# Two mixture-of-experts phases on one core: a fixed first expert pair, its weights loaded beside the routing, and the gate row applied at PSUM eviction

## The chip, the cores and the metric

One core of a Trainium2 chip runs the whole program. TensorE (PE) multiplies matrices into PSUM, VectorE (DVE) and ScalarE (ACT) do elementwise work, GpSimd (POOL) issues indirect gathers, SyncE (SP) issues most DMAs. The metric is the device time of one execution in microseconds (us); lower is better. All data is float32.

## The reference, cut to what matters

The program is two transformer-like blocks in a row over 1024 tokens of width 1024; each ends in a mixture of experts with 32 experts of inner width 512. The change touches only the expert parts, which compute, for both blocks alike:

```python
t   = modulate(rmsnorm(x), shift, scale)                 # 1024 x 1024
grp = argmax(t @ w_rg + b_rg)                            # 1 of 4 groups
j   = top_2(experts of that group, from t @ w_re + b_re) # 2 of 8 experts
y_e = (silu(t @ w_gate[e]) * (t @ w_up[e])) @ w_down[e]  # for its two experts
y   = sum over the two experts of gate * y_e
x   = x + g2 * y                                         # g2: one row of 1024 values
out = rmsnorm(x, final_w)
```

Which tokens go to which expert depends on the data, so the kernel sorts tokens by expert at run time.

## The kernel before, in words

`moe_phase` runs twice, once per block, and each time in three parts; each part is a block of its own, at whose end the engines meet.

**The front** (line 163 on) handles 8 tiles of 128 tokens. SP loads the 8 tiles of x into `X`; ACT's queue loads the parameter rows (`srow`, `nrow`, `shrow`, semaphore `s_par`) and the small router weights (`s_wr`). For each tile ACT squares and sums, DVE computes the reciprocal root, scales the tile into `xs` (line 276) and adds the shift row (lines 272 and 279); SP stores the tile to the DRAM array `xr` (line 168); PE transposes it and multiplies it with the router weights. `xs` has a slot for each of the 8 tiles. DVE goes through the tiles in order, and each engine's instructions are issued in the order written.

After the last tile DVE computes the routing in a long chain of small instructions (lines 282 to 394), each waiting for the one before (`link`). It counts the tokens of each expert and cuts them into blocks: *big* blocks of up to 128 rows, and at most one *small* block of up to 64 rows for what is left. A rest of over 64 tokens becomes a big block, so an expert with 64 tokens or fewer has one small block. `nbig` and `nsml` hold the numbers of blocks per expert (lines 324 to 329). A *pair* is one slot for a big block and one for a small block, 192 rows in all; small blocks that outnumber the big ones also go into big slots. The number of pairs is the larger of the number of big blocks and half of all blocks, rounded up. DVE then makes two tables: `blk` (which experts pair i uses, and the number of pairs) and `slot_tok` (which token stands in each row), and SP stores both to DRAM (lines 171 and 173).

**The pairs** (`expert_pairs`, line 482 on) are a hardware loop on each engine, whose bounds are read from `blk`. Per pair SP loads twelve weight pieces of 1 MB: `w_a[0..3]` (gate and up of the big block's expert), `w_b[0..3]` (the same of the small block's), then `w_a[4..5]` and `w_b[4..5]` (down). There is one buffer for each piece; SP loads a piece of the next pair when PE has used that of this pair (`s_used`). All of SP's DMAs go through one queue. POOL loads the list of tokens of a block (`idx_a`, `idx_b`, line 562) and gathers the rows with it from `xr` (`x_a`, `x_b`, line 565), one pair ahead. PE transposes the rows (lines 645, 588 and 598), multiplies (lines 607, 617, 628 and 639), and DVE copies the results `ps_y` and `ps_b` from PSUM (lines 737 and 740) to `y_a` and `y_b`, which ACT's queue stores to `yrows`.

**The combine** (line 415 on): POOL gathers each token's two rows from `yrows` (lines 423 and 425), at most four tiles ahead of DVE; per tile ACT multiplies the first with its gate, DVE adds the gated second (line 444), multiplies with the row `g2row` (line 446), adds to `X` (line 447), and the final norm follows (lines 451 to 454), with ACT's square and root between. SP loads `g2row` and `frow` ahead of the loop and stores the tiles.

Of the kernel before, what the change touches and what calls it, by code (L numbers as in the profile page):

```python
# [5 lines left out]
P = 128  # L6
D = 1024
# [30 lines left out]
def moe_phase(nc, tag, x_in, mod, norm_w, w_rg, b_rg, w_re, b_re, w_gate, w_up, w_down, final_w, x_out, yrows, pool_dma):  # L38
# [14 lines left out]
    with ExitStack() as ctx:  # L53
# [14 lines left out]
        junk = sb("junk", [P, D])  # L68


        with ExitStack() as c2:
# [6 lines left out]
            xs = sb2("xs", [P, T, D])  # L78
# [36 lines left out]
            cnt = sb2("cnt", [P, NE])  # L115
            nbig, nsml = sb2("nbig", [P, NE]), sb2("nsml", [P, NE])
# [41 lines left out]
            s_st = sem("st")  # L158

            with nc.Block() as block:  # L160
                @block.sync
                def _(sp):
                    for t in range(T):
                        sp.dma_start(X[:, t, :], x_t[t]).then_inc(s_x[t], 16)

                    for t in range(T):
                        sp.wait_ge(s_xs, t + 1)
                        sp.dma_start(xr_t[t], xs[:, t, :]).then_inc(s_st, 16)

                    sp.wait_ge(s_blk, 1)  # L170
                    sp.dma_start(blk_dram.rearrange("o (i k) -> (o i) k", k=4), ids[0:NPAIR, :]).then_inc(s_st, 16)
                    sp.wait_ge(s_blk, 2)
                    sp.dma_start(slot_tok.rearrange("(a b) o -> a (b o)", b=SB), tab[:, :]).then_inc(s_st, 16)
                    sp.wait_ge(s_st, 16 * (T + 2))
# [50 lines left out]
                def _(pe):  # L225
                    pe.wait_ge(s_const, 7)
                    pe.wait_ge(s_wrc, 2)
                    for t in range(T + 1):
                        if t < T:
                            pe.wait_ge(s_xs, t + 1)  # L230
                            if t >= 2:
                                pe.wait_ge(s_xT, t - 1)
                            for j in range(J):
                                last = nc.tensor.transpose(ps_t[:, t % 2, j, :], xs[:, t, j::J], ident[:, :])
                            last.then_inc(s_tr, 1)
# [17 lines left out]
                def _(v):  # L253
# [13 lines left out]
                    for t in range(T):  # L267
                        v.wait_ge(s_sq, t + 1)
                        nc.vector.tensor_scalar(ss[:, t:t + 1], ss[:, t:t + 1], 1.0 / D, EPS, ALU.mult, ALU.add).then_inc(s_var, 1)
                        if t >= 1:  # L270
                            v.wait_ge(s_xm, t)
                            nc.vector.tensor_tensor(xs[:, t - 1, :], xs[:, t - 1, :], shrow[:, :], ALU.add).then_inc(s_xs, 1)
# [3 lines left out]
                        nc.vector.scalar_tensor_tensor(out=xs[:, t, :], in0=X[:, t, :], scalar=rstd[:, t:t + 1],  # L276
                                                       in1=srow[:, :], op0=ALU.mult, op1=ALU.mult).then_inc(s_xm, 1)
                    v.wait_ge(s_xm, T)
                    nc.vector.tensor_tensor(xs[:, T - 1, :], xs[:, T - 1, :], shrow[:, :], ALU.add).then_inc(s_xs, 1)
# [44 lines left out]
                    link(nc.vector.tensor_scalar(nbig[:, :], cnt[:, :], float(SB), None, ALU.is_gt))  # L324
                    for k in range(1, SEQ // P):
                        link(nc.vector.scalar_tensor_tensor(out=nbig[:, :], in0=cnt[:, :], scalar=float(P * k + SB),
                                                            in1=nbig[:, :], op0=ALU.is_gt, op1=ALU.add))
                    link(nc.vector.tensor_scalar(thr[:, :], nbig[:, :], float(P), None, ALU.mult))
                    link(nc.vector.tensor_tensor(nsml[:, :], cnt[:, :], thr[:, :], ALU.is_gt))
                    for n_, end, st in ((nbig, bend, bst), (nsml, send, sst)):  # L330
# [65 lines left out]
        expert_pairs(nc, tag, (w_gate, w_up, w_down), xr_dram, slot_tok, blk_dram, yrows, ident, s_idx, s_xb, sem)  # L396

        with ExitStack() as c2:
# [6 lines left out]
            g2row = sb2("g2row", [P, D])  # L405
# [10 lines left out]
            with nc.Block() as block:  # L416
# [12 lines left out]
                def _(v):  # L429
# [7 lines left out]
                    v.wait_ge(s_row, 32)  # L437
                    for t in range(T + 1):
                        if t < T:
# [6 lines left out]
                            link(nc.vector.tensor_tensor(a, a, g2row[:, :], ALU.mult))  # L446
# [26 lines left out]
                def _(sp):  # L473
                    sp.dma_start(g2row[:, :], mod[5 * D:6 * D].partition_broadcast(P)).then_inc(s_row, 16)
# [7 lines left out]
def expert_pairs(nc, tag, weights, xr_dram, slot_tok, blk_dram, yrows, ident, s_idx, s_xb, sem):  # L482

    w_gate, w_up, w_down = weights
    NE, NF = w_gate.shape[0], w_gate.shape[2]
# [4 lines left out]
    with ExitStack() as ctx:  # L490
# [6 lines left out]
        w_a = [sb(f"wa{p}", [P, WF]) for p in range(6)]  # L497
        w_b = [sb(f"wb{p}", [P, WF]) for p in range(6)]
# [6 lines left out]
        y_a, y_b = sb("yra", [P, D]), sb("yrb", [P, NF])  # L505
        ps_x = ps("ps_x", [P, J, P])
# [5 lines left out]
        s_wa = [sem(f"wa{p}") for p in range(6)]  # L512
        s_wb = [sem(f"wb{p}") for p in range(6)]
# [4 lines left out]
        s_ya, s_yb, s_sta, s_stb, s_one = (sem(k) for k in ("yca", "ycb", "sta", "stb", "one"))  # L518

        g_dram, u_dram = (w.rearrange("e (p j) f -> e p (j f)", j=J) for w in (w_gate, w_up))  # L520
        d_dram = w_down.rearrange("e (h p c) d -> e h p (c d)", h=2, c=2)
# [3 lines left out]
        def pairs(eng):  # L525
            return eng.value_load(blk_dram[0:1, 2:3], min_val=1, max_val=NPAIR)

        def piece(e, p):
            return (g_dram, u_dram)[p // 2][e][:, p % 2 * WF:(p % 2 + 1) * WF] if p < 4 else d_dram[e][p - 4]

        with nc.Block() as block:
            @block.sync
            def _(sp):
                n = pairs(sp)
                sp.sem_inc(s_used, 12)
                with sp.Fori(0, n) as i:
# [147 lines left out]
            def _(act):  # L684
                n = pairs(act)
                act.sem_inc(s_sila, 1)
# [21 lines left out]
            def _(v):  # L708
                n = pairs(v)
                for s in (s_hida, s_hidb, s_hta, s_htb, s_hTb, s_ya, s_yb):  # L710
                    v.sem_inc(s, 1)

# [7 lines left out]
                with v.Fori(0, n) as i:  # L720
# [16 lines left out]
                    nc.vector.tensor_copy(y_a[:, :], ps_y[:, :]).then_inc(s_ya, 1)  # L737
                    v.wait_ge(s_used, 12 * i + 24)
                    v.wait_ge(s_stb, 32 * i + 32)
                    nc.vector.tensor_copy(y_b[:, :], ps_b[:, :, :].rearrange("p a f -> p (a f)")).then_inc(s_yb, 1)  # L740
# [2373 lines left out]
```

## Time and profile before

| | us |
|---|---|
| timed runs, median of 3 | 3217.04 (3213.65 to 3218.8) |
| the profiled execution | 3201.59 |
| its span, first to last instruction | 3200.0 |
| PE / DVE / ACT / POOL busy in the span | 2692.3 / 1265.3 / 642.6 / 235.2 |
| first expert phase: front, routing, handover, pairs, combine | 974 to 1761 |
| second expert phase, the same | 2448 to 3200 |

The shares of busy time are averages over stages that differ. The stages of the expert phases are read one by one from the table by stretches and the timelines. A time of a DMA "to landing" is counted from its issue to the moment when its semaphore says that all has arrived.

### The profile page before, as it was taken

To read this page: it belongs to the slowest core of one execution; us is meant where nothing else is said; L and a number is where in the kernel's file an instruction comes from. 1 tells how busy PE (TensorE), PEld (TensorE's weight loads), DVE (VectorE), ACT (ScalarE), POOL (GpSimd) and SP (SyncE) were. 2 spreads that over 40 slices of the span, in tenths; PEclk is the share of its full clock that TensorE was granted. 3 is DMA by queue.
4 is the path that set the end of the run, shared out by engine and by line. 5 is a ranking of instruction groups with operands and counts; after the bars stand their busy time and mean duration, and the time that the engine had idled before them with its cause. 6 is when DMAs were issued, how large, how long until landed. Compare 5 with 4: busy or idle time off the path is not lost. (4 is left out here: it accounts for less than half of the span.)

```text
span 3200.0 us, 35537 instructions
## 1 busy us (share of the span) xinstructions
PE 2692.3 (84%) x13358; PEld 1793.9 (56%) x13358; DVE 1265.3 (40%) x1878; ACT 642.6 (20%) x1025; POOL 235.2 (7%) x246
## 2 busy tenths in 40 slices
PE   4999987877794699999992698897976399999992
PEld 2888866752673345445441587786765245445441
DVE  4666217865525211111115555672443411111115
ACT  3322314541302000000002421243121000000002
POOL 0000000000000100000002121111000000000002
PEclk6999998998896799999996799899998599999996
DMA  6742235779523799999995415443644499999995
GB/s 232 261 149 70 82 111 177 232 253 421 207 86 134 313 407 411 412 409 412 412 406 184 119 47 112 80 124 132 211 168 166 160 406 412 409 407 410 411 406 189
DMA packets 294549, 812.03 MB, mean 254 GB/s; under 512 B 38428, under 2 KB 160824, under 8 KB 232240
## 3 DMA queue, kind: packets, MB, share of 16 engines
q1 hardware_dynamic: 246680, 700.08, 58.6%
q10 hardware_dynamic: 32504, 64.66, 5.6%
q0 software_dynamic: 15264, 45.92, 4.1%
q8 instruction: 67, 1.10, 0.1%
q14 instruction: 34, 0.28, 0.0%
HBM read 692.65 MB, written 117.91 MB: 253 GB/s over the span
## 5 line engine op out<-in xcount | busy, mean ns | idle before, releaser
L628 PE MATMUL m_ps_y<-m_wa,m_hTa 128*128 128x512 f32 x560 | 255.5, 599 | 0.0
L607 PE MATMUL m_ps_ga<-m_wa,m_xTa 128*128 128x512 f32 x560 | 254.2, 608 | 0.0
L617 PE MATMUL m_ps_b<-m_wb,m_xTb 128*64 128x256 f32 x2240 | 249.5, 381 | 0.0
L607 PE MATMUL m_ps_ua<-m_wa,m_xTa 128*128 128x512 f32 x560 | 246.0, 592 | 0.0
L1057 PE MATMUL xp_acc<-xp_xh,xp_wh 128*128 128x512 f32 (+3 forms) x600 | 222.3, 371 | 0.0
L1059 PE MATMUL xp_acc<-xp_xh,xp_wl 128*128 128x512 f32 (+3 forms) x600 | 220.4, 367 | 0.0
L1058 PE MATMUL xp_acc<-xp_xl,xp_wh 128*128 128x512 f32 (+3 forms) x600 | 220.3, 367 | 0.0
L617 PEld LDWEIGHTS m_ps_b<-m_wb,m_xTb 128*64 128x64 f32 x2240 | 157.8, 137 | 102.2 <-issue 26.5
L724 DVE TENSOR_TENSOR m_hida<-m_ps_ua,m_sila 128x512 f32<-128x512 f32 x35 | 24.2, 691 | 471.0 <-PE m_ps_ua L607 471.0
L693 ACT ACT_TABLE_LOAD x35 | 44.9, 1283 | 793.5 <-PE m_ps_ga L607 793.5
L2291 PE MATMUL xq_acc<-xq_xh,xq_wh 128*128 128x512 f32 x448 | 181.5, 405 | 10.4 <-DVE xq_xl L2713 5.3
L607 PEld LDWEIGHTS m_ps_ua<-m_wa,m_xTa 128*128 128x128 f32 x560 | 106.6, 190 | 133.7 <-issue 133.7
L2292 PE MATMUL xq_acc<-xq_xl,xq_wh 128*128 128x512 f32 x448 | 178.2, 398 | 0.0
L2293 PE MATMUL xq_acc<-xq_xh,xq_wl 128*128 128x512 f32 x448 | 178.0, 397 | 0.0
L607 PEld LDWEIGHTS m_ps_ga<-m_wa,m_xTa 128*128 128x128 f32 x560 | 105.4, 193 | 122.3 <-issue 119.8
L628 PEld LDWEIGHTS m_ps_y<-m_wa,m_hTa 128*128 128x128 f32 x560 | 101.2, 191 | 103.0 <-issue 100.3
L639 PE MATMUL m_ps_b<-m_wb,m_hTb 128*64 128x512 f32 x560 | 127.9, 599 | 0.0
L1057 PEld LDWEIGHTS xp_acc<-xp_xh,xp_wh 128*128 128x128 f32 (+1 forms) x600 | 112.1, 187 | 20.3 <-issue 0.6
L1058 PEld LDWEIGHTS xp_acc<-xp_xl,xp_wh 128*128 128x128 f32 (+1 forms) x600 | 112.2, 187 | 19.7
L1059 PEld LDWEIGHTS xp_acc<-xp_xh,xp_wl 128*128 128x128 f32 (+1 forms) x600 | 111.8, 186 | 19.8
L726 DVE COPY m_hTa<-m_ps_h 128x512 f32<-128x512 f32 x35 | 24.2, 691 | 243.3 <-PE m_ps_h L666 243.3
L2281 POOL TENSOR_TENSOR xq_wl<-xq_raw,xq_wh 128x1024 fp32r<-128x1024 f32 (+1 forms) x32 | 78.6, 2457 | 373.4 <-ACT xq_wh L2276 373.4
(531 smaller groups left out, 4286.5 us busy)
## 6 DMA issues: line engine op xcount, KB each, us to landing
m_wa<-in_w_dram SPq DMA_DIRECT2D x102, 1024.0 KB, 15.1
m_wb<-in_w_dram SPq DMA_DIRECT2D x102, 1024.0 KB, 17.0
m_wa<-in_w_eg_dram SPq DMA_DIRECT2D x36, 1024.0 KB, 15.0
m_wa<-in_w_eu_dram SPq DMA_DIRECT2D x36, 1024.0 KB, 13.2
m_wb<-in_w_eg_dram SPq DMA_DIRECT2D x36, 1024.0 KB, 12.8
m_wb<-in_w_eu_dram SPq DMA_DIRECT2D x36, 1024.0 KB, 16.1
m_wa<-in_w_ed_dram SPq DMA_DIRECT2D x36, 1024.0 KB, 15.6
m_wb<-in_w_ed_dram SPq DMA_DIRECT2D x36, 1024.0 KB, 17.6
```

What stands on the lines that cost most here:

```text
L607: last = nc.tensor.matmul(out[:, :], xT_a[:, j, :], w[:, k, :], start=(j == 0), stop=(j == J - 1))
L617: last = nc.tensor.matmul(ps_b[c * SB:(c + 1) * SB, p // 2, :], xT_b[:, j, :], w[:, k, c * HF:(c + 1) * HF], start=(j == 0), stop=(j == J ...
L628: last = nc.tensor.matmul(ps_y[:, d * NF:(d + 1) * NF], hT_a[:, k, :], w[:, c, d * NF:(d + 1) * NF], start=(k == 0), stop=(k == JF - 1))
L639: last = nc.tensor.matmul(ps_b[d * SB:(d + 1) * SB, :, :], hT_b[:, c, h * SB:(h + 1) * SB], w[:, c, d * NF:(d + 1) * NF], start=(k == 0), ...
L693: nc.scalar.activation(sil_a[:, :], ps_ga[:, :], ACT.Silu).then_inc(s_sila, 1)
L1057: nc.tensor.matmul(o, h, xh[:, j, a:a + w], start=(j == 0), stop=False)
L1058: nc.tensor.matmul(o, h, xl[:, j, a:a + w], start=False, stop=False)
L1059: last = nc.tensor.matmul(o, l, xh[:, j, a:a + w], start=False, stop=(j == J - 1))
L2281: nc.gpsimd.tensor_tensor(wl[:, n % 2, 0:k, :], raw[:, n % 2, 0:k, :], wh[:, n % 2, 0:k, :].bitcast(F32), ALU.subtract).then_inc(s_lo, 1)
L2291: nc.tensor.matmul(o, wh[:, n % 2, j, :], x_h[:, j, tok], start=(j == 0), stop=False)
L2292: nc.tensor.matmul(o, wh[:, n % 2, j, :], x_l[:, j, tok], start=False, stop=False)
L2293: last = nc.tensor.matmul(o, wl[:, n % 2, j, :], x_h[:, j, tok], start=False, stop=(j == k - 1))
```

## The change

1. The weight buffers and their semaphores move from `expert_pairs` to `moe_phase`. SP's queue in the front issues the twelve loads of the first pair, for expert 0 as the big block and expert 1 as the small one, after the parameter rows and router weights have landed and before the stores of `xs`. SP's loop over the pairs starts at 1.
2. `xs` has 4 slots instead of 8. DVE's scaling of tile t waits, from tile 4 on, until tile t - 4 has been transposed and its store has landed (one semaphore per slot).
3. The routing makes sure that the first big block belongs to expert 0 (at least one, and no small block) and the first small one to expert 1 (always one).
4. `g2row` and its multiply leave the combine. The row is loaded on ACT's queue at the start of the pairs as `g2a` and, folded in two halves, `g2b`; the two copies from PSUM become multiplies with it. DVE waits for these loads before its first copy.

```diff
-            xs = sb2("xs", [P, T, D])
+            RXS = 4
+            xs = sb2("xs", [P, RXS, D])
...
                     for t in range(T):
                         sp.dma_start(X[:, t, :], x_t[t]).then_inc(s_x[t], 16)
+                    sp.wait_ge(s_par, 48)
+                    sp.wait_ge(s_wr, 32)
+                    for w, s_w, ps in ((w_a, s_wa, range(4)), (w_b, s_wb, range(4)), (w_a, s_wa, (4, 5)), (w_b, s_wb, (4, 5))):
+                        for p in ps:
+                            sp.dma_start(w[p][:, :], piece(0 if w is w_a else 1, p)).then_inc(s_w[p], 16)
                     for t in range(T):
                         sp.wait_ge(s_xs, t + 1)
-                        sp.dma_start(xr_t[t], xs[:, t, :]).then_inc(s_st, 16)
+                        sp.dma_start(xr_t[t], xs[:, t % RXS, :]).then_inc(s_sr[t % RXS], 16)
...
                         v.wait_ge(s_rstd, t + 1)
-                        nc.vector.scalar_tensor_tensor(out=xs[:, t, :], in0=X[:, t, :], scalar=rstd[:, t:t + 1],
+                        if t >= RXS:
+                            v.wait_ge(s_tr, t - RXS + 1)
+                            v.wait_ge(s_sr[t % RXS], 16 * (t // RXS))
+                        nc.vector.scalar_tensor_tensor(out=xs[:, t % RXS, :], in0=X[:, t, :], scalar=rstd[:, t:t + 1],
...
-                    link(nc.vector.tensor_scalar(nbig[:, :], cnt[:, :], float(SB), None, ALU.is_gt))
+                    nc.vector.tensor_scalar(cntb[:, 0:1], cnt[:, 0:1], float(SB), None, ALU.add)
+                    link(nc.vector.tensor_copy(cntb[:, 1:NE], cnt[:, 1:NE]))
+                    link(nc.vector.tensor_scalar(nbig[:, :], cntb[:, :], float(SB), None, ALU.is_gt))
+                    link(nc.vector.memset(nbig[:, 0:1], 1.0))
...
                     link(nc.vector.tensor_tensor(nsml[:, :], cnt[:, :], thr[:, :], ALU.is_gt))
+                    link(nc.vector.memset(nsml[:, 1:2], 1.0))
...
-                    v.wait_ge(s_row, 32)
+                    v.wait_ge(s_row, 16)
...
-                            link(nc.vector.tensor_tensor(a, a, g2row[:, :], ALU.mult))
...
-                    sp.dma_start(g2row[:, :], mod[5 * D:6 * D].partition_broadcast(P)).then_inc(s_row, 16)
...
-                with sp.Fori(0, n) as i:
+                with sp.Fori(1, n) as i:
...
                 n = pairs(act)
+                act.dma_start(g2a[:, :], g2.partition_broadcast(P)).then_inc(s_g2, 16)
+                for d in range(2):
+                    act.dma_start(g2b[d * SB:(d + 1) * SB, :], g2[d * NF:(d + 1) * NF].partition_broadcast(SB)).then_inc(s_g2, 16)
...
+                v.wait_ge(s_g2, 48)
...
-                    nc.vector.tensor_copy(y_a[:, :], ps_y[:, :]).then_inc(s_ya, 1)
+                    nc.vector.tensor_tensor(y_a[:, :], ps_y[:, :], g2a[:, :], ALU.mult).then_inc(s_ya, 1)
...
-                    nc.vector.tensor_copy(y_b[:, :], ps_b[:, :, :].rearrange("p a f -> p (a f)")).then_inc(s_yb, 1)
+                    nc.vector.tensor_tensor(y_b[:, :], ps_b[:, :, :].rearrange("p a f -> p (a f)"), g2b[:, :], ALU.mult).then_inc(s_yb, 1)
```

## Rows read from the trace of the kernel before

**Rows 1.** By stretches: us; busy (xcount) PE, PEld, DVE, ACT, POOL; clock; DMA share; GB/s
```profile
974.00:1013.00 39.00, 19.89 (x163) 19.86 (x163) 22.61 (x35) 16.64 (x31) 2.03 (x9) 0.71 0.68 252
...
1050.00:1078.30 28.30, 2.95 (x16) 2.53 (x16) 1.29 (x2) 0.00 (x0) 4.04 (x6) 0.50 0.74 282
1078.30:1700.00 621.70, 621.53 (x2702) 310.09 (x2700) 105.88 (x145) 40.74 (x54) 54.45 (x71) 1.00 0.99 398
```

**Rows 2.** Timeline of ACT (start, duration): first and last of 18, first phase
```profile
1087.50 1.28 ACT L693 ACT_TABLE_LOAD   x1 [64.23 <-PE m_ps_ga L607]
...
1672.58 1.28 ACT L693 ACT_TABLE_LOAD   x1 [20.16 <-PE m_ps_ga L607]
```

**Rows 3.** DMA issues: count, KB each, us to landing; `in_w_dram`: second phase
```profile
m_wa<-in_w_dram SPq DMA_DIRECT2D x102, 1024.0 KB, 15.1
```

**Rows 4.** Timeline of the fronts, first phase (three rows) and second
```profile
992.17 0.50 POOL L193 COPY m_wr<-m_wrg 128x32 f32<-128x32 f32 x1 [16.76 <-DMA m_wre<-in_w_re_dram]
...
1001.23 1.28 DVE L276 SCALAR_TENSOR_TENSOR m_xs<-m_X,m_rstd,m_srow 128x1024 f32<-128x1024 f32 x1
...
1003.88 1.28 DVE L276 SCALAR_TENSOR_TENSOR m_xs<-m_X,m_rstd,m_srow 128x1024 f32<-128x1024 f32 x1
...
2466.11 0.54 POOL L193 COPY m_wr<-m_wrg 128x32 f32<-128x32 f32 x1 [16.96 <-DMA m_wre<-in_w_router_expert_dram]
...
2475.21 1.29 DVE L276 SCALAR_TENSOR_TENSOR m_xs<-m_X,m_rstd,m_srow 128x1024 f32<-128x1024 f32 x1
```

**Rows 5.** The program's first load (issued at 0.9), and the stretch 16 to 20
```profile
mod_ring<-in_w_mod_dram SPq DMA_DIRECT2D x1, 1024.0 KB, 5.0
...
16.00:20.00 4.00, 2.02 (x16) 0.15 (x16) 0.00 (x0) 0.00 (x0) 0.00 (x0) 1.00 1.01 428
```

**Rows 6.** Landings of the first pair's first load (issued 1056.0) and last (1069.3)
```profile
m_wa<-in_w_eg_dram SPq DMA_DIRECT2D x1, 1024.0 KB, 5.1
...
m_wb<-in_w_ed_dram SPq DMA_DIRECT2D x1, 1024.0 KB, 27.4
```

**Rows 7.** Timeline of the handover, first phase
```profile
1054.38 0.76 POOL L562 DMA_DIRECT2D m_idxa<-m_slot_tok  x1 [61.37 <-issue]
...
1057.69 1.02 POOL L565 DMA_INDIRECT m_xa<-m_xr,m_idxa  x1 [2.55 <-DMA m_idxa<-m_slot_tok]
...
1068.70 0.92 POOL L565 DMA_INDIRECT m_xb<-m_xr,m_idxb  x1 [9.40 <-DMA m_idxb<-m_slot_tok]
...
1078.36 9.02 PE L607 MATMUL m_ps_ga<-m_wa,m_xTa 128*128 128x512 f32 x16
```

**Rows 8.** Landings: handover (1057, 1068), combine (1721, 1703.8, 1703.1)
```profile
m_xa<-m_xr,m_idxa POOLq DMA_INDIRECT x1, 9.2
...
m_xb<-m_xr,m_idxb POOLq DMA_INDIRECT x1, 8.3
...
m_ya<-yrows,m_pos POOLq DMA_INDIRECT x1, 4.6
...
m_ya<-yrows,m_pos POOLq DMA_INDIRECT x1, 6.9
...
m_g2row<-mod SPq DMA_DIRECT2D x1, 512.0 KB, 3.4
```

**Rows 9.** Timeline of DVE in the combine, first phase
```profile
1723.79 1.23 DVE L446 TENSOR_TENSOR m_ya<-m_ya,m_g2row 128x1024 f32<-128x1024 f32 x1
...
1729.32 1.23 DVE L446 TENSOR_TENSOR m_ya<-m_ya,m_g2row 128x1024 f32<-128x1024 f32 x1
1730.58 1.23 DVE L447 TENSOR_TENSOR m_X<-m_X,m_ya 128x1024 f32<-128x1024 f32 x1
```

**Rows 10.** Costliest groups: count | busy us, mean ns of one | idle before
```profile
L724 DVE TENSOR_TENSOR m_hida<-m_ps_ua,m_sila 128x512 f32<-128x512 f32 x35 | 24.2, 691 | 471.0 <-PE m_ps_ua L607 471.0
...
L726 DVE COPY m_hTa<-m_ps_h 128x512 f32<-128x512 f32 x35 | 24.2, 691 | 243.3 <-PE m_ps_h L666 243.3
```

**Rows 11.** Timeline of the routing chain, one small instruction
```profile
1030.21 0.19 DVE L329 TENSOR_TENSOR m_nsml<-m_cnt,m_thr 128x32 f32<-128x32 f32 x1
```

## The prediction before the run

> **What bounds the kernel now.** The profile was read from the stage table down. Cut into stretches [rows 1], the first expert phase shows three kinds of time: a front of 39 us (norm, router logits) in which no engine is full; a handover of 28 us between the routing tables and the first expert matmul, with TensorE 2.95 us busy and the DMA engines at 0.74; and the pair loop, 622 us, in which TensorE is busy 621.5 us at full clock while DMA moves 398 GB/s. Loop: the gate activation of the first pair and that of the 18th lie 585.1 us apart, 17 periods of 34.42 us [rows 2]. That is TensorE's own pace from the very first pair on; no pair, the first included, waited for weights. So loading 12.6 MB earlier shortens no pair; it can only shorten the handover. The second phase repeats this with 17 pairs (102 pieces at 6 a pair) [rows 3].
>
> Next came the timeline of the front, because the change puts new work there. DVE scales one tile every 2.65 us, tile 4 at 1001.23 and tile 5 at 1003.88, and the small router weights are down at 992.17 (POOL copies them then) [rows 4]. Last, the timeline of the combine, whose chain is DVE alone: one tile every 5.53 us (1723.79 to 1729.32) [rows 9].
>
> **The change part by part** (per phase; a plus is time added)
>
> *Weights ahead of the stores: the front.* SP now waits for the parameter rows and the router weights, issues twelve loads of 1 MB, and only then the stores of the scaled tiles. The tile buffer shrinks from 8 slots to 4, so DVE's scaling of tile 4 now waits until the store of tile 0 has landed. That store stands behind twelve loads on SP's queue. What a queue does with that is seen in the handover of before: the first of twelve loads landed 5.1 us after its issue, the last one 27.4 us after its own, although that was issued 13 us later than the first [rows 6]: they land one after the other. With nothing else moving, the first 1 MB on that queue takes 5.0 us and the stream then runs at 428 GB/s [rows 5], so 2.45 us per further MB and 1.22 us for a 0.5 MB store. Store 0 lands at 992.17 + 5.0 + 11 x 2.45 + 1.22 = 1025.3; tile 4 was due at 1001.23: +24.1. In the second phase 2466.11 + 33.2 = 2499.3 against 2475.21: +24.1 [rows 4]. Stores 1 to 3 follow 1.2 us apart, faster than DVE's 2.65, so only the first one is waited for. Behind the waiting instruction stand the last four tiles, and with them the transposes, the logits and the whole routing chain; nothing there has slack, since DVE starts a tile every 2.65 us with no idle between. Bounds: without the start-up (12.6 MB at 428, plus the store) 30.6 us after 992.17, +21.6; at the loop's 398 GB/s 35.3 us, +26.3. I take +24.1, from the row of an undisturbed stream.
>
> The Trainium skill's page "DMA: Bandwidth & Descriptors", section "Queues, rings and completion order", says that each DMA engine takes a ring's descriptors in order, but also that completion need not be first in, first out for one issuing engine. By its first half the store waits as above; if the second half held for these transfers, the term would vanish (first rival). Rows 6 show the first. The same page's "Specifications" give about 358 GB/s of HBM per core; by that the term would be an estimated +29.6 and the total about 11 us more, but rows 5 measured 428.
>
> *The handover.* The weights no longer share it. Before, the gather of the 128 rows was sent at 1057.69 and took 9.2 us (1066.9); the list for the 64 rows came 1.8 us behind it, its gather was sent at 1068.70 and took 8.3; after the transposes the first expert matmul ran at 1078.36 [rows 7, 8]. Undisturbed, the nearest gather is the quickest of the combine, 4.6 us [rows 8]. Both at 4.6: -4.6 and -3.7, and of the 1.8 perhaps 0.7: -9.0. Bounds: the second gather is half the size (1.2 less) and the whole 1.8 goes: -11.3; both gathers as slow as the combine's first, 6.9 with others beside it [rows 8]: -2.3 - 1.4 = -3.7. What is late next is still the second gather, as all weights have long landed. The new loads of the gate row on ACT's queue (1 MB in three broadcasts) fall into the same microseconds, which is why I stay above the lower bound. DVE waits for them before its first copy, with every row copy queued behind; the same broadcast took 3.4 us in the combine [rows 8], and DVE's first copy is due some 10 us after POOL's first issue, so they cost nothing unless they land later than that.
>
> *Routing arithmetic.* Four more small DVE instructions, three of them waited for, 0.19 us by the nearest row [rows 11]: +0.6 (0.3 to 0.8). The blocks change kind, not number: by the reference's routing of the given inputs expert 0 has 23 and 53 tokens, so its small block becomes a big one, and expert 1 has 28 and 31, one small block already. 35 blocks and 33 blocks stay 18 and 17 pairs.
>
> *Rows leaving PSUM.* A copy becomes a multiply with an SBUF row: 0 us. At 128x512 from PSUM, multiply and copy both take 691 ns [rows 10], and in the loop DVE is busy 105.9 of 621.7 us under TensorE [rows 1]. If that cover were gone, a tenth more on three times 691 ns would be 0.2 us a pair, 7 us over 35 pairs. SP's loop starts at the second pair, whose pieces are asked for as before when TensorE has used the first pair's.
>
> *Combine.* Eight multiplies by the gate row leave a chain of DVE alone. From one to the next instruction that is 1.26 us (1729.32 to 1730.58) [rows 9]: 8 x 1.26 = -10.1. Tiles would then follow every 4.27 us; a gather of up to 7 us, sent three tiles ahead, is still early. The 0.5 MB row load that goes stood before the first gathers: at most 1.2 us at 428 GB/s, at least 0; I take 0.6. Together -10.7 (-10.1 to -11.3).
>
> *Sum.* +24.1 - 9.0 + 0.6 - 10.7 = +5.0 per phase, +10.0 in all: 3201.6 -> 3211.6 for the profiled execution. The timed median stands 15.4 us above that execution (3217.0), and I carry the difference over: **3227 us**. From the bounds: 21.6 - 11.3 + 0.3 - 11.3 = -0.7 and 26.3 - 3.7 + 0.8 - 10.1 = +13.3 per phase, so 3216 to 3244.
>
> **Rivals**
>
> *The store is not held back* (faster). If the stores pass the loads, or land beside them, the front keeps its pace and the rest remains: 2 x (0.6 - 9.0 - 10.7) = -38: 3179. For it: nothing in the code orders a store behind a load. Against it: the landings of rows 6. Chance 0.10.
>
> *The gains come out at their best* (no change). The list for the small block lands with the first gather, the half-size gather is quicker, and the combine's gathers start 1.2 us sooner: 24.1 + 0.6 - 11.3 - 11.3 = +2.1 per phase: 3221, under 0.2% (6.4 us, about what a measurement of this kernel can tell from no change). For it: 2.95 us of TensorE work in a 28 us handover leave room. Against it: the gate-row broadcasts in the same window. Chance 0.20.
>
> *The broadcasts take the weights' place* (slower by more). One place, the handover: if 1 MB of broadcasts makes the gathers take 6.9 us, it gives -3.7 only, and 24.1 + 0.6 - 3.7 - 10.7 = +10.3 per phase: 3238. It decides once the broadcasts are still moving when the first gather is sent. For it: both start when the loop's engines have read the pair count. Against it: 1 MB is 2.4 us of the stream, and the gather is sent 3.3 us after the first list load. Chance 0.15.
>
> *The weights stream slower than the undisturbed stream did* (slower by more): at the loop's 398 GB/s [rows 1] the front loses 26.3 instead of 24.1, 3231. The figure of the Trainium skill's page above would make it an estimated 3238. Against it: nothing else moves in that stretch but a few small rows. Chance 0.03.
>
> *The fixed pair adds a pair*, that is, the change does more than it says: +34.4 per phase [rows 2], 3261 if in one. Against it: the counts above. Chance 0.02.
>
> **How the numbers follow.** My forecast has 0.50. Faster: 0.10 and a tail of the second rival, 0.11. Within 0.2%: most of the second rival and a fifth of my own case, 0.25. Slower: 0.64. The range reaches from 3211 to 3242: the bounds, widened below by 5 us for the spread of the timed runs (3213.7 to 3218.8); it leaves out the fast rival, an added pair and thin tails, under 0.2.
>
> **What would show it.** In the profile after: DVE idle for some 24 us before the scaling of tile 4, ended by the store of tile 0, in both phases, and no transposes in that time; the twelve loads at 420 GB/s or more from the moment of the router weights; the first gather at under 6 us, and the first expert matmul some 15 us after the first list load instead of 24; pairs still 34.4 us; tiles of the combine 4.3 us apart. I am wrong if tile 4 starts much before 32 us after the router weights, if the gathers stay at 8 to 9 us, or if a pair's period moves.

## The result, and the profile after

The changed kernel takes 3237.64 us (median of 4 runs, 3233.84 to 3239.33) against 3216.18 for the kernel before in the same series (3213.65 to 3218.8): ratio 1.0081, 95% interval [1.0046, 1.0116] (the two medians alone give 1.0067, inside it). It is slower by 21.5 us where 10 were forecast. The profiled execution took 3236.40 us, its span is 3234.8: 34.8 more than the span of before. The two differences don't agree because executions of the kernel before fall in two groups some 17 us apart (3196 to 3206 and 3213 to 3221; of 84 executions, 42 are in each); its profile is of the lower group and the runs that were timed against this result are of the higher one.

The two profiles, cut at the same instructions, with the forecast per phase:

| stage | forecast | first phase, before to after | second phase, before to after |
|---|---|---|---|
| router weights to scaling of tile 4 | +24.1 | 9.06 to 36.19 (+27.1) | 9.10 to 34.36 (+25.3) |
| tile 4 to first sum of the router logits | 0 | 15.29 to 26.32 (+11.0) | 15.41 to 26.33 (+10.9) |
| routing chain to the tables | +0.6 | 33.20 to 33.74 (+0.5) | 33.20 to 33.74 (+0.5) |
| tables to first expert matmul | -9.0 | 28.64 to 19.74 (-8.9) | 27.58 to 20.75 (-6.8) |
| pairs, to the first gather of the combine | 0 | 625.40 to 625.74 (+0.3) | 591.69 to 590.47 (-1.2) |
| combine, to the last multiply of the final norm | -10.7 | 52.52 to 41.45 (-11.1) | 52.50 to 41.51 (-11.0) |
| sum | +5.0 | +19.1 | +17.7 |

All that lies outside the two expert phases is some 2 us shorter. Every row but the second came out within some 3 us of its forecast; the second was not in the forecast at all.

The timeline of the fronts in the kernel after answers [rows 4] (start, duration; in brackets the idle time before and what ended it; the first seven rows are of the first phase):

```profile
989.04 0.51 POOL L213 COPY m_wr<-m_wrg 128x32 f32<-128x32 f32 x1 [16.72 <-DMA m_wre<-in_w_re_dram]
989.06 0.81 SPq L182 DMA_DIRECT2D m_wa<-in_w_eg_dram  x2
...
995.20 3.34 SPq L182 DMA_DIRECT2D m_wb<-in_w_ed_dram  x2
995.45 1.28 DVE L300 SCALAR_TENSOR_TENSOR m_xs<-m_X,m_rstd,m_srow 128x1024 f32<-128x1024 f32 x1
998.59 37.63 SPq L186 DMA_DIRECT2D m_xr<-m_xs  x8
1025.23 1.28 DVE L300 SCALAR_TENSOR_TENSOR m_xs<-m_X,m_rstd,m_srow 128x1024 f32<-128x1024 f32 x1 [27.16 <-DMA m_xr<-m_xs]
...
1051.55 0.19 DVE L307 TENSOR_TENSOR m_L<-m_ps_l,m_br 128x32 f32<-128x32 f32 x1 [15.68 <-PE m_ps_l L259]
...
2517.61 1.28 DVE L300 SCALAR_TENSOR_TENSOR m_xs<-m_X,m_rstd,m_srow 128x1024 f32<-128x1024 f32 x1 [25.30 <-DMA m_xr<-m_xs]
```

SP asks for the twelve pieces as soon as the router weights are down (989.04) and issues the first store at 998.59. DVE scales tile 3 at 995.45 and then stands idle for 27.16 us until that store has landed. That is the wait of the forecast, ended by what the forecast named. What it did not hold is the row at 1051.55: DVE idles again, 15.68 us, this time for TensorE.

The landings of the first load, the last load and the first store on SP's queue (count, KB each, us from issue), to be set beside [rows 6]:

```profile
m_wa<-in_w_eg_dram SPq DMA_DIRECT2D x1, 1024.0 KB, 4.9
...
m_wb<-in_w_ed_dram SPq DMA_DIRECT2D x1, 1024.0 KB, 27.4
m_xr<-m_xs SPq DMA_DIRECT2D x1, 512.0 KB, 26.5
```

The store landed at 998.59 + 26.5 = 1025.1, and DVE went on at 1025.23.

The stretches of that front (us; busy and count of PE, PEld, DVE, ACT, POOL; granted clock; DMA share; GB/s) answer to [rows 1]; the last row is the loop:

```profile
989.00:996.00 7.00, 6.00 (x37) 5.92 (x38) 3.84 (x7) 3.81 (x6) 0.85 (x2) 0.67 0.84 318
996.00:1000.00 4.00, 4.00 (x39) 4.00 (x38) 2.07 (x4) 2.55 (x6) 0.00 (x0) 1.00 1.01 426
1000.00:1024.00 24.00, 0.93 (x9) 0.81 (x8) 0.00 (x0) 0.00 (x0) 0.00 (x0) 0.58 1.01 412
1028.00:1044.00 16.00, 16.00 (x78) 16.00 (x79) 7.65 (x10) 5.28 (x9) 0.00 (x0) 0.50 0.33 133
...
1105.30:1727.30 622.00, 621.58 (x2700) 309.55 (x2700) 106.03 (x145) 40.76 (x54) 54.37 (x71) 1.00 0.97 389
```

And TensorE's timeline after the wait:

```profile
1027.83 1.97 PE L254 MATMUL m_ps_t<-m_ident,m_xs 128*128 128x128 f32 x8 [26.90 <-DVE m_xs L293]
1029.59 3.47 PE L259 MATMUL m_ps_l<-m_wr,m_xT 128*128 128x36 f32 x16
1032.87 1.95 PE L254 MATMUL m_ps_t<-m_ident,m_xs 128*128 128x128 f32 x8
```

The opening of the front and the first router sum in the kernel before, to compare:

```profile
993.11 3.65 PE L234 MATMUL m_ps_t<-m_ident,m_xs 128*128 128x128 f32 x16 [25.76 <-POOL m_wr L194]
...
998.52 1.16 PE L234 MATMUL m_ps_t<-m_ident,m_xs 128*128 128x128 f32 x8
...
1016.52 0.19 DVE L282 TENSOR_TENSOR m_L<-m_ps_l,m_br 128x32 f32<-128x32 f32 x1 [4.79 <-PE m_ps_l L239]
```

In 996 to 1000 the engine of the changed kernel is at full clock (1.00, the 2.4 GHz level) and does 39 instructions. Then it has nothing to do for 26.90 us and the granted clock falls to 0.50 (1.2 GHz). When the tiles come back, it works without a gap, 16.00 of 16.00 us, and stays at 0.50: 78 instructions in 16 us, half the earlier rate; 8 transposes take 1.95 us, where the kernel before took 1.16. A tile now takes 1032.87 - 1027.83 = 5.04 us instead of 2.65, TensorE sets the pace of the last four tiles instead of DVE, and 15.3 us become 26.3. A busy share of 100% is no sign of speed here; the clock beside it and the count of instructions are.

The handover, against [rows 7], and below it the landings of its two gathers and its first list, against [rows 8]:

```profile
1089.94 0.76 POOL L578 DMA_DIRECT2D m_idxa<-m_slot_tok  x1 [100.06 <-issue]
1094.73 1.02 POOL L581 DMA_INDIRECT m_xa<-m_xr,m_idxa  x1 [4.03 <-DMA m_idxa<-m_slot_tok]
...
1100.05 0.92 POOL L581 DMA_INDIRECT m_xb<-m_xr,m_idxb  x1 [3.69 <-DMA m_idxb<-m_slot_tok]
...
1105.03 9.40 PE L623 MATMUL m_ps_ga<-m_wa,m_xTa 128*128 128x512 f32 x16
```

```profile
m_xa<-m_xr,m_idxa POOLq DMA_INDIRECT x1, 4.4
...
m_xb<-m_xr,m_idxb POOLq DMA_INDIRECT x1, 3.7
...
m_idxa<-m_slot_tok POOLq DMA_DIRECT2D x1, 0.5 KB, 3.9
```

First list to first expert matmul: 15.1 us instead of 24.0. The gathers gave more than forecast (4.8 and 4.6), and the first list load took part of it back: from its issue to the gather 4.79 us, against 3.31 in [rows 7].

The combine, against [rows 9], and the two instructions that take the rows out of PSUM (group by line; busy us, mean ns of one):

```profile
1750.25 1.28 DVE L472 SCALAR_TENSOR_TENSOR m_ya<-m_yc,m_gate,m_ya 128x1024 f32<-128x1024 f32 x1
...
1754.53 1.28 DVE L472 SCALAR_TENSOR_TENSOR m_ya<-m_yc,m_gate,m_ya 128x1024 f32<-128x1024 f32 x1
```

```profile
L757 DVE TENSOR_TENSOR m_yra<-m_ps_y,m_g2a 128x1024 f32<-128x1024 f32 x35 | 42.9, 1224 | 108.8 <-PE m_ps_y L644 108.8
...
L760 DVE TENSOR_TENSOR m_yrb<-m_ps_b,m_g2b 128x512 f32<-128x512 f32 x35 | 24.2, 692 | 82.9 <-PE m_ps_b L655 82.9
```

A tile every 4.28 us (5.53 before); the multiply out of PSUM costs what the copy did (1225 and 691 ns in the same view of before).

### The profile page after: what moved, and what is told of

The parts are those of the page before. It is cut to its first block and busy times, and to the rows that moved or that the text cites. A ratio compares the mean times of both kernels' runs of the same rounds, so it can differ in the third digit from the quotient of the medians.

```text
span 3234.8 us, 35461 instructions
## 1 busy us (share of the span) xinstructions
PE 2713.4 (84%) x13358; PEld 1813.7 (56%) x13358; DVE 1246.7 (39%) x1870; ACT 643.1 (20%) x1025; POOL 236.0 (7%) x246
## 5 line engine op out<-in xcount | busy, mean ns | idle before, releaser
L633 PEld LDWEIGHTS m_ps_b<-m_wb,m_xTb 128*64 128x64 f32 x2240 | 157.7, 137 | 102.3 <-issue 26.5
L2311 PE MATMUL xq_acc<-xq_xh,xq_wh 128*128 128x512 f32 x448 | 181.6, 405 | 10.7 <-DVE xq_xl L2733 5.6
L254 PE MATMUL m_ps_t<-m_ident,m_xs 128*128 128x128 f32 x128 | 27.4, 389 | 105.9 <-POOL m_wr L214 54.1
## 6 DMA issues: line engine op xcount, KB each, us to landing
m_wb<-in_w_dram SPq DMA_DIRECT2D x102, 1024.0 KB, 12.6
m_wb<-in_w_eu_dram SPq DMA_DIRECT2D x36, 1024.0 KB, 13.1
m_wb<-in_w_ed_dram SPq DMA_DIRECT2D x36, 1024.0 KB, 15.3
```

The costliest lines, as they stand in the source:

```text
L254: last = nc.tensor.transpose(ps_t[:, t % 2, j, :], xs[:, t % RXS, j::J], ident[:, :])
L633: last = nc.tensor.matmul(ps_b[c * SB:(c + 1) * SB, p // 2, :], xT_b[:, j, :], w[:, k, c * HF:(c + 1) * HF], start=(j == 0), stop=(j == J ...
L2311: nc.tensor.matmul(o, wh[:, n % 2, j, :], x_h[:, j, tok], start=(j == 0), stop=False)
```

## The experiments

The theory after the two traces: two costs stand against the gains, the store behind the loads, and TensorE's clock that falls in that wait. Rivals: that the longer second stage comes from something else (weights landing in SBUF beside TensorE's reads, the smaller tile buffer), and that the wait is a matter of bandwidth, not of one queue's order.

**The kernel before, unchanged.** No edit.

> The kernel before, unchanged, traced beside the others on one chip. Theory A (the timed gap of 21.5 us is smaller than the gap of 34.8 us between the two spans because the kernel before ran 15 us longer in its timed runs than in the execution that was traced, in a place that a trace can show): its span here is 3205 to 3217 and some stretch of an expert phase's front is longer than before, with TensorE at half its clock there. Rival B (the two traced executions are typical and the timed runs scatter): span 3200 plus or minus 3, front of 42.5 us from the loads to the first router sum in both phases. Ratio 1.000 in either case.

3210.81 us (3197.9 to 3220.4), ratio 1.0009 [0.9985, 1.0034]. The trace is of the lower group (span 3198.1) and has both fronts at full clock from tile 4 on, 15.29 and 15.37 us from tile 4 to the router sum. So this run alone did not show what the higher group is.

**The changed kernel again.** No edit.

> The changed kernel, unchanged, on the same chip. Expected by all theories: tile 4's scaling 36 us after the router weights, last four tiles 5.0 us each at half clock, ratio to the kernel before between 1.0065 and 1.011.

3235.17 us (3233.2 to 3240.3), ratio 1.0093 [1.0064, 1.0122]; 36.02 and 34.22 us to tile 4, 26.32 and 26.33 from there. The half clock after the wait is there in both traces and both phases, and the times form one group.

**Keeping TensorE at work in the wait.** Ahead of tile 4 it multiplies 56 times into a PSUM tile that nobody reads.

```diff
                         if t < T:
+                            if t == RXS:
+                                pe.wait_ge(s_par, 48)
+                                for k in range(56):
+                                    nc.tensor.matmul(ps_d[:, :], ident[:, :], shrow[:, 0:512], start=True, stop=True)
                             pe.wait_ge(s_xs, t + 1)
```

> The changed kernel with 56 idle multiplications (128 x 128 by 128 x 512, results unused) on TensorE in the time in which it would wait for tile 4. Theory A (TensorE lost its clock because it stood idle for 25 us in the wait; 11 us per phase of the loss are this): the last four tiles take 2.65 us each again, from tile 4's scaling to the first router sum 15.3 us instead of 26.3, 22 us less than the changed kernel in all, so about the time of the kernel before (ratio 0.999 to 1.004). Rival C (the slow matmuls come from something else than the idle time, such as the order of stores or the traffic): still 26 us, ratio as for the changed kernel.

3266.28 us (3260.9 to 3275.6), ratio 1.0189 [1.0158, 1.022]: a miss in size. One such multiplication is two records of 0.43 us, so the 56 took 48.3 us and ended some 23 us after the wait was over (first phase). The tiles behind them came every 2.65 us again.

**The same with 29.**

> As the run with 56 idle multiplications, but 29: each takes two records of 0.43 us (112 records took 48.3 us), so 56 ran 23 us past the end of the wait and 29 should end with it (24.8 us). Theory A (the clock fell because TensorE stood idle in the wait): the four last tiles take 2.65 us each, tile 4's scaling to the first router sum 15 to 16 us instead of 26.3 in both phases, timed 3211 to 3216 on a chip where the changed kernel takes 3235. Rival C (order or traffic): 26 us again, 3235.

3225.51 us (3222.8 to 3233.0), ratio 1.0059 [1.0036, 1.0082], some 10 us under the changed kernel; the expected 3211 to 3216 were missed, because only the first phase came out as expected. TensorE's timeline there, and two stretches, the wait and the tiles behind it:

```profile
1001.77 25.14 PE L254 MATMUL m_ps_d<-m_shrow,m_ident 128*128 128x512 f32 x58
1028.70 1.16 PE L259 MATMUL m_ps_t<-m_ident,m_xs 128*128 128x128 f32 x8 [1.79 <-DVE m_xs L298]
1029.69 1.87 PE L264 MATMUL m_ps_l<-m_wr,m_xT 128*128 128x36 f32 x16
1031.40 1.11 PE L259 MATMUL m_ps_t<-m_ident,m_xs 128*128 128x128 f32 x8
```

```profile
1004.00:1020.00 16.00, 16.00 (x39) 7.15 (x38) 0.00 (x0) 0.00 (x0) 0.00 (x0) 1.00 1.01 422
...
1028.00:1042.00 14.00, 12.64 (x112) 12.53 (x112) 9.06 (x15) 8.23 (x12) 0.00 (x0) 1.00 0.38 154
```

The wait is as long as before (36.07 us to tile 4), but 8 transposes take 1.16 us instead of 1.97 and a tile 2.70; tile 4 to the router sum is 15.27 us, where the kernel before had 15.29. That is the whole of the second term, taken away by idle work alone, with the loads, the buffer and the wait in place: the term is the clock. In the second phase TensorE was at half clock before the wait already, so the idle work began 6 us later after the router weights, ran past the end of the wait, and only 4.0 us came back. There the idle work also brought the clock up: 0.74 from 2487 to 2505, 1.00 from 2505 to 2516, and the four tiles behind it ran at 1.12 us for 8 transposes.

**The loads behind the stores.** The loop of twelve loads moves below the loop of stores, and SP's two waits ahead of it go.

```diff
-                    sp.wait_ge(s_par, 48)
-                    sp.wait_ge(s_wr, 32)
-                    (the loop of twelve loads)
                     for t in range(T):
                         sp.wait_ge(s_xs, t + 1)
                         sp.dma_start(xr_t[t], xs[:, t % RXS, :]).then_inc(s_sr[t % RXS], 16)
+                    (the loop of twelve loads)
```

> The changed kernel with SP's twelve loads issued after the eight stores instead of before them; all else kept. Theory A (the loss is the store of tile 0 behind 12.6 MB on one queue, and the cold clock that follows from it): no wait at tile 4, front 42.5 us as before, and the gains stay (handover 7 to 9, combine 11 per phase, routing -0.5): 18 to 19 us per phase less than the kernel before, 36 to 38 in all, ratio 0.988 to 0.990. Rival D (the loads themselves, wherever they stand, slow the front and the routing through shared DMA engines): front or routing longer by 5 us or more per phase, ratio over 0.992.

3176.99 us (3160.9 to 3182.0), ratio 0.989 [0.9856, 0.9925]. DVE's timeline, tile 4 and first router sum of the first phase, and the same sum of the second:

```profile
998.22 1.28 DVE L298 SCALAR_TENSOR_TENSOR m_xs<-m_X,m_rstd,m_srow 128x1024 f32<-128x1024 f32 x1
...
1013.51 0.19 DVE L305 TENSOR_TENSOR m_L<-m_ps_l,m_br 128x32 f32<-128x32 f32 x1 [4.78 <-PE m_ps_l L257]
...
2486.56 0.19 DVE L305 TENSOR_TENSOR m_L<-m_ps_l,m_br 128x32 f32<-128x32 f32 x1 [15.68 <-PE m_ps_l L257]
```

Tile 4 stands 9.09 us after the router weights, as before the change, with the tile buffer still at 4 slots: the smaller buffer by itself costs nothing. The handover is as short as in the changed kernel (14.75 and 14.79 us from the first list to the matmul), so the weights need no place ahead of the stores to be early enough. All gains stay and the wait is gone: some 58 us below the changed kernel of the same series. The second phase shows the clock by itself: no wait, and yet this front ran at 0.50, 32.32 us from tile 4 to the router sum. Four of the six runs took 3175 to 3182, the profiled one (3180.68) among them, two some 3161.

**The gate row alone**, in the kernel before: the row applied as the rows leave PSUM (with its three loads on ACT's queue at the start of the pairs), the multiply out of the combine, nothing else.

```diff
-                            link(nc.vector.tensor_tensor(a, a, g2row[:, :], ALU.mult))
...
-                    nc.vector.tensor_copy(y_a[:, :], ps_y[:, :]).then_inc(s_ya, 1)
+                    nc.vector.tensor_tensor(y_a[:, :], ps_y[:, :], g2a[:, :], ALU.mult).then_inc(s_ya, 1)
```

> The kernel before with the gate row moved to the evictions and the multiply taken out of the combine; nothing else of the change. Both theories: combine 41.5 us instead of 52.5 in both phases, pairs still 34.42 us, traced span 22 us under the kernel before's 3198 to 3200 where TensorE's clock is the same in both; it bounds what the three broadcasts cost in the handover, where the weights still load: 0 to 2 us more there.

3194.27 us (3176.5 to 3200.5), ratio 0.9938 [0.9907, 0.9968]. The combine takes 42.0 and 41.1 us (52.5 before), the pairs 626.1 and 591.6. The handover, 25.9 and 24.9 us, lies at or a little above that of before (24.0 and 23.0 in its first trace, 25.05 and 24.8 in its second): the three broadcasts there cost at most some 2 us. The profiled execution (span 3190.8) is 7 to 9 us below those of before and not 22, because its second front ran at half clock, 32.32 us from tile 4 to the router sum.

**The stores on ACT's queue**, the loads first on SP's as in the change.

```diff
-                        sp.dma_start(xr_t[t], xs[:, t % RXS, :]).then_inc(s_sr[t % RXS], 16)
...
+                            act.wait_ge(s_xs, u + 1)
+                            act.dma_start(xr_t[u], xs[:, u % RXS, :]).then_inc(s_sr[u % RXS], 16)
```

> The changed kernel with the eight stores of the scaled tiles on ACT's queue instead of SP's; the twelve loads keep their place on SP's queue, the buffer its 4 slots. Theory A (the wait is a matter of one queue's order): store 0 lands among the loads, tile 4's scaling 9 to 16 us after the router weights instead of 36, the clock mostly kept, 3170 to 3195 timed. Rival E (the wait is a matter of bandwidth: a store among 12.6 MB of loads waits for them on any queue): tile 4 still 30 us or more after the router weights.

3186.22 us (3174.9 to 3196.9), ratio 0.9922 [0.9899, 0.9944]. DVE's tiles 4 and 5 in the first phase, the landings of the stores of tiles 0, 1 and 3 (issued at 990.84, 996.77 and 1002.16), then two stretches of its front (columns as above):

```profile
1000.64 1.28 DVE L298 SCALAR_TENSOR_TENSOR m_xs<-m_X,m_rstd,m_srow 128x1024 f32<-128x1024 f32 x1
...
1005.09 1.28 DVE L298 SCALAR_TENSOR_TENSOR m_xs<-m_X,m_rstd,m_srow 128x1024 f32<-128x1024 f32 x1 [1.77 <-DMA m_xr<-m_xs]
```

```profile
m_xr<-m_xs ACTq DMA_DIRECT2D x1, 512.0 KB, 3.0
...
m_xr<-m_xs ACTq DMA_DIRECT2D x1, 512.0 KB, 8.2
...
m_xr<-m_xs ACTq DMA_DIRECT2D x1, 512.0 KB, 10.2
```

```profile
1000.00:1004.00 4.00, 4.00 (x37) 4.00 (x37) 3.25 (x6) 3.55 (x6) 0.00 (x0) 1.00 0.99 396
...
1016.00:1020.00 4.00, 4.00 (x21) 4.00 (x21) 0.00 (x0) 1.61 (x2) 0.00 (x0) 0.50 1.02 424
```

Tile 4 starts 9.09 us after the router weights in both phases. By itself this does not decide against bandwidth: the store that it waits for left ACT's queue 0.7 us ahead of the first load (991.57) and had landed before the stream was under way, not among the loads as expected. The stores of tiles 1 to 3 decide it. They were issued among the same 12.6 MB of loads and landed after 8.2 to 10.2 us; in the changed kernel, behind the loads on one queue, the same three took 25.6, 24.6 and 23.7 us. So the long wait was the order of one queue, not bandwidth. But beside the stream a store still takes 8 to 13 us, tiles 5 to 7 of the first phase each wait 1 to 2 us for one, and after a gap of 1.51 us before tile 5's transposes TensorE fell to 0.50 as well: 24.41 us from tile 4 to the sum. The clock had been expected to be mostly kept. (In the second phase it was at 0.50 throughout, 32.30.)

**Six loads ahead of the stores, six behind.** The list of the change is cut after `w_b[1]`.

```diff
-                    (twelve loads)
+                    first(w_a, s_wa, range(4)); first(w_b, s_wb, range(2))
                     (the stores)
+                    first(w_b, s_wb, range(2, 4)); first(w_a, s_wa, (4, 5)); first(w_b, s_wb, (4, 5))
```

> The changed kernel with six of the twelve loads ahead of the stores and six behind them. One queue's order (theory): the wait of tile 4 is shorter by six loads, 6 x 2.45 = 14.7 us: tile 4 some 21.5 us after the router weights instead of 36.2. A start-up cost of the stream or anything fixed (rival): the wait shrinks by clearly less than 14.7. TensorE's clock: with an idle time of some 12 us instead of 27, if it still falls, tile 4 to the first router sum stays at 26.3 and the time is 3237 - 29 = 3208; if 12 us are short enough, 15.3 and 3186. Handover as in the changed kernel (the later six loads land within the routing), 14.8 from the list load to the first expert matmul.

3209.6 us (3207.5 to 3214.1), ratio 0.9995 [0.9978, 1.0012]. DVE's timeline at tile 4 of the first phase; then stretches of TensorE's wait and of the work after it:

```profile
1014.55 1.28 DVE L307 SCALAR_TENSOR_TENSOR m_xs<-m_X,m_rstd,m_srow 128x1024 f32<-128x1024 f32 x1 [12.51 <-DMA m_xr<-m_xs]
```

```profile
1005.00:1009.00 4.00, 0.00 (x0) 0.00 (x0) 0.00 (x0) 0.00 (x0) 0.00 (x0) 0.86 1.01 369
1009.00:1013.00 4.00, 0.00 (x0) 0.00 (x0) 0.00 (x0) 0.00 (x0) 0.00 (x0) 0.50 0.96 342
...
1033.00:1037.00 4.00, 4.00 (x21) 4.00 (x20) 0.00 (x0) 2.31 (x2) 0.00 (x0) 0.50 1.01 426
```

Tile 4 starts 21.55 and 20.16 us after the router weights, 14.6 and 14.2 less than with twelve: 2.4 us a load, as [rows 5] say. The clock term did not shrink with the wait: 26.32 us in both phases, and the time is that of the forecast for a clock that still falls (3208). Half the wait costs the whole clock.

**Loads last, and ten idle multiplications at each front's start**, while x is on its way.

```diff
                     pe.wait_ge(s_const, 7)
+                    pe.wait_ge(s_x[0], 16)
+                    for k in range(10):
+                        nc.tensor.matmul(ps_d[:, :], ident[:, :], X[:, 0, 0:512], start=True, stop=True)
```

> The kernel with the loads after the stores, and ten idle multiplications on TensorE at the start of each front (from the landing of the first tile on, while it would wait for the router weights). Theory A with its second part (the two groups of timed runs, about 18 us apart, are fronts in which TensorE's clock rises or does not; the traced run with the loads last had its second front at half clock, 32.3 us from tile 4 to the first router sum against 15.3 in its first): both fronts at full clock in every run, one group of times at 3155 to 3165. Rival F (the groups come from elsewhere): two groups 16 to 20 us apart as before.

3175.77 us (3160.5 to 3179.8), ratio 0.9899 [0.987, 0.9928]. The profiled execution, 3160.54, had both fronts at 15.29 us, but six of the eight runs took 3172 to 3180: the one group did not come. TensorE was idle for 3.21 us between the idle work and the first transposes, and its clock fell there, to 0.72 from 988 to 992, before it rose again.

**The same with fourteen**, which closes that gap to 0.61 us (and to nothing in the second phase).

> Loads behind the stores, and fourteen idle multiplications at each front's start instead of ten, so that TensorE is busy until about the first transposes. If the two groups of times come from the fronts' clock alone: one group at about 3160, the lower of the two seen with ten. If the gap of 3 us was not the reason, or the grouping comes from elsewhere: again runs at 3160 and at 3178.

3164.38 us (3162.5 to 3167.0, 5 runs), ratio 0.9852 [0.9825, 0.9879], the best version: 15.29 and 15.28 us in the fronts, and no run near 3178. Five runs don't prove that none would be.

**The kernel before with the fourteen.**

> The kernel before with the same fourteen idle multiplications at each front's start, nothing else. If the clock of the fronts makes its two groups of times: one group at 3197 to 3205, some 12 us below the present median. If not: two groups as before, 3198 to 3221. If they come late or disturb the loads of x: slower than before.

3205.66 us (3196.9 to 3218.4), ratio 0.999 [0.9968, 1.0012]: the expected single group did not come. The profiled execution is of the upper group (3218.43), and stretches of its first front show where the time lies:

```profile
992.00:996.00 4.00, 3.12 (x18) 1.94 (x17) 3.44 (x5) 0.57 (x2) 0.98 (x2) 1.00 0.64 260
996.00:1000.00 4.00, 3.40 (x28) 3.10 (x27) 2.24 (x4) 3.78 (x7) 0.00 (x0) 0.97 0.06 25
1000.00:1004.00 4.00, 4.00 (x21) 4.00 (x20) 3.96 (x7) 2.42 (x6) 0.00 (x0) 0.50 0.60 247
```

The engine came into the front at 1.00, and the clock dropped to 0.50 just before 1000, in the middle of it, with gaps of 0.88, 0.22 and 0.38 us in the engine's work and no long wait ahead. From tile 4 to the router sum this front took 30.52 us, the other 15.29: one front at half clock is some 15 to 17 us. That is the distance of the two groups, and in the three traces in which a front without the long wait ran at half clock throughout from tile 4 on in one phase only (this one, the loads last, the gate row alone) the time lay in the upper group of its kernel. The second front is the likelier one: in the ten traces without idle multiplications at a front's start, the clock rose to 1.00 within the first two tiles of the first front in all ten, of the second front in five. No execution of the unchanged kernel before was profiled in its upper group, so it is likely, but not shown, that its groups are the clock of this front.

## Why the prediction was wrong

The direction and the mechanism of the wait were right: the store behind the loads ends DVE's wait, and it costs more than the handover and the combine give. By steps, in the profiled executions (3201.6 forecast to 3211.6, measured 3236.4: 24.8 more):

- *The step that failed* is the end of "Weights ahead of the stores: the front": the last four tiles were let run on at 2.65 us a tile after the wait. The prediction itself said that TensorE would have no transposes in that time, and [rows 1] had a stretch at 0.50 in the handover, where the engine was almost idle; it did not ask at what clock the engine comes back. Measured: +11.0 and +10.9, 21.9 of the 24.8. The opening of the front before would have misled here: after 25.76 us without work the engine came to 1.00 within two tiles. Behind the wait it stayed at 0.50 to the router sum in all six fronts that were traced with it (26.3 us from tile 4 in each). The run with 29 idle multiplications takes the term away in the phase where they fill the wait.
- *The wait itself*: +27.1 and +25.3 for 24.1, 4.2 together. The forecast let twelve loads and one store pass one after the other. By the stretches, 7 x 318 + 4 x 426 + 24 x 412 KB = 13.8 MB had moved between 989 and 1024, and the loads are 12.6 MB; the last of them landed just then (issued at 996.4, 27.4 to landing). So some 1.2 MB of the stores behind had gone ahead of the last load's end, and 1.2 MB is 2.9 us of that stream. By that count a later transfer moves on while an earlier one is not all there. In the second phase SP's queue had moved 13.1 MB when the last load landed; 0.5 MB ahead of it is 1.2 us, and 1.2 were measured there. The Trainium skill's page "DMA: Bandwidth & Descriptors", section "Queues, rings and completion order", says that each of the 16 engines takes its descriptors in ring order and that completion is not first in, first out; the trace agrees with the first half (26.5 us behind the loads). Of the second it shows only that 1.2 MB of stores moved before the last load had landed; no store landed ahead of the last load (last load 1023.8, first store 1025.1).
- *Handover*: -8.9 for -9.0 in the first phase by other terms than forecast (the gathers -9.5, their lists +0.6), -6.8 in the second, where POOL also asked for the first list 1.5 us later after the tables (6.13 us instead of 4.62; some 6 us in all nine traces with the early loads, some 4.5 in the four without; how they do it stays open). The rival in which the broadcasts slow the gathers did not come: 4.4 and 3.7 us. The broadcasts are 0.79 MB (512 KB and twice 128 KB), not the 1 MB of the forecast. What slows beside them are the list loads: 3.7 and 3.5 us to landing in the run with the gate row alone, 2.4 in both phases of the kernel before.
- *Routing* (+0.5), *rows leaving PSUM* (0), *pairs* (585.1 us between the first and last gate activation, as in [rows 2]) and *combine* (-11.1, -11.0) came out as worked out.
- *The carry-over to the median*: 15.4 us were added because the timed runs of before lay so far above its profile. The changed kernel's median lies 1.2 us above its own profile. The difference is a front of the kernel before at half clock in those runs, if the groups are what the last experiment makes of them; the changed kernel pays most of that in every run, in both fronts. The two errors cancel in part: 24.8 - 14.2 = 10.6 us over the forecast of 3227.
- *The rival "the store is not held back"*, 3179 us, was false for this change, yet its sum was good: the kernel with the loads behind the stores measured 3176.99, by its ratio some 35 us below the kernel before where the rival had 38.
- *A slip without weight*: the bounds of the sum end at 3244, the range that is said to be these bounds at 3242.

What stays open: why TensorE stays at half clock behind the wait although it works without a gap, and why a front without any wait runs at half clock in some executions and not in others. Filling the gap at its start was not enough in the kernel before.

## What to carry to other kernels

A wait that is put into a stage with TensorE work costs its own length and can then cost the clock of the work behind it: look at the granted clock before and after the engine's idle times in the profile at hand, and price the work behind a new idle time at the lower level too. Early loads belong behind the stores that the next step waits for, as long as they land before their use (3177 us here); with the stores on another queue the long wait went too, but smaller ones stayed (3186). Ahead of carrying a median's distance from the profile over to the changed kernel, find out what it consists of.

## What the runs showed of the hardware that was not expected

- TensorE stayed at the lower level while it was busy 16.00 of 16.00 us with 128x128 transposes and 36-column multiplications. With the same instructions it rose to 1.00 in the opening of the fronts before (16 transposes in 3.65 us at 0.50, then 1.16 and 1.12 us for 8). The same opening, 16 transposes in 3.65 us, was not followed by a rise in the second front with the loads last, so the instructions alone do not decide it. In no trace did it rise in a front later than in the first two tiles, other than in idle multiplications of 128x512. The Trainium skill's page "TensorE: Matmul & The Clock Gate", section "Part 4: PE-mode transpose", says that full clock doesn't engage for transposes; the rows of this case differ: 8 transposes among router multiplications took 1.12 us at 1.00 and 1.95 us at 0.50.
- It also fell from 1.00 to 0.50 within a front, with gaps of 0.22 to 0.88 us only (the kernel before with fourteen idle multiplications).
- A 0.5 MB store took 2.6 us to land with nothing ahead of it (the changed kernel's fifth, issued at 1027.80), 8 to 13 us on another queue beside a stream of loads, and 26.5 us behind that stream on its own queue.
- An idle multiplication of 128x128 by 128x512 in float32 is two records of 0.43 us at full clock.
